# Three reorderings in a two-block transformer kernel: attention's logarithms, the rows of a norm boundary, and one modulation sum

## The diff under test

The attention part writes the logarithms of pairs 1 to 3 into tiles 78 to 81, where the squares stood, and the wait for the previous pair's scaling moves from the logarithm to the exponential; a small logarithm stands before the wait for the sums. DVE scales the next pair's unrotated rows (`nope_scaled`) before its splits, and folds the squares after the softmax's scaling. At a boundary the pieces 0 and 2 are written to H in two parts of two tiles, piece 2 comes before piece 1, and TensorE waits for the first part only before the first product. The last modulation sum before the first boundary is transposed by TensorE between the token halves of the last `w_out` unit.

```diff
--- before.py
+++ after.py
@@ -107,6 +107,9 @@
 PIECES = [(0, 0), (1, 0), (0, 1), (1, 1), (2, 0), (2, 1), (3, 0), (3, 1)]
 
 
+H_ORDER = (0, 2, 1, 3, 4, 5, 6, 7)
+
+
 DOWN_LAST = [(0, 0), (0, 1), (1, 0), (1, 1), (0, 2), (1, 2), (0, 3), (1, 3)]
 
 
@@ -181,7 +184,7 @@
 ADA_FIRST = ADA_BEFORE + sum(ADA_IN_W_IN.values())
 
 
-SUM_IN_W_OUT = {9: 6, 17: 7, 26: 8, 31: 9}
+SUM_IN_W_OUT = {9: 6, 17: 7, 26: 8}
 ROW_TURN_IN_W_OUT = 6
 
 
@@ -297,6 +300,7 @@
 
         xhat, x_turned, xt_in, mc_done = sem("xhat"), sem("x_turned"), sem("xt_in"), sem("mc_done")
         ft_in, h_tb, x_half = sem("ft_in"), sem("h_tb"), sem("x_half")
+        ft_two, h_two = sem("ft_two"), sem("h_two")
 
         act_chain, dve_chain, pool_chain = sem("act_chain"), sem("dve_chain"), sem("pool_chain")
 
@@ -660,8 +664,10 @@
                 q, tb = PIECES[n]
                 act.wait_ge(x_turned, 8 * k - 4 + n + 1)
                 if n >= 4:
-                    act.wait_ge(h_tb, 8 * (k - 1) + n - 4 + 1)
+                    act.wait_ge(h_tb, 8 * (k - 1) + H_ORDER.index(n - 4) + 1)
                 for t in range(4):
+                    if n in (0, 2) and t == 2:
+                        ins.then_inc(ft_two, 1)
                     ins = nc.scalar.activation(FT[n % 4][:, t, :], PAIR[pairs[q % 2]][:, tb, t * P:(t + 1) * P],
                                                ACT.Identity, scale=MC[:, 4 * q + t:4 * q + t + 1],
                                                bias=MOD[:, shift + 4 * q + t:shift + 4 * q + t + 1])
@@ -952,21 +958,26 @@
             def head_squares(hp):
                 if hp:
                     act.wait_ge(hd_ss, hp)
+                if hp >= 2:
+                    act.wait_ge(hd_rt, hp)
                 nc.scalar.activation(tiles(78, 2), tiles(8 + 2 * hp, 2), ACT.Square).then_inc(hd_sq, 1)
                 nc.scalar.activation(tiles(80, 1), tiles(16 + hp, 1), ACT.Square).then_inc(hd_sq, 1)
                 nc.scalar.activation(tiles(81, 2), tiles(2 * hp, 2), ACT.Square).then_inc(hd_sq, 1)
 
             def head_log(hp):
 
+                if hp:
+                    nc.scalar.activation(SM[:, 12:13], TINY, ACT.Ln)
                 act.wait_ge(hd_ss, hp + 1)
+                nc.scalar.activation(tiles(78 if hp else 73, 4), flat("CCAA"[hp]), ACT.Ln, bias=TINY, scale=1.0 / 192)\
+                    .then_inc(hd_ms, 1)
+
+            def head_exp(hp):
+
+                act.wait_ge(hd_ms, hp + 1)
                 if hp:
                     act.wait_ge(hd_scaled, hp)
-                nc.scalar.activation(tiles(73, 4), flat("CCAA"[hp]), ACT.Ln, bias=TINY, scale=1.0 / 192).then_inc(hd_ms, 1)
-
-            def head_exp(hp):
-
-                act.wait_ge(hd_ms, hp + 1)
-                nc.scalar.activation(tiles(73, 4), tiles(73, 4), ACT.Exp, scale=-0.5).then_inc(hd_rt, 1)
+                nc.scalar.activation(tiles(73, 4), tiles(78 if hp else 73, 4), ACT.Exp, scale=-0.5).then_inc(hd_rt, 1)
 
             split([(lat_ev, 1)], src=R, first=1)
             for n in range(7):
@@ -1220,14 +1231,18 @@
                 nc.vector.tensor_scalar(x_hat_of(k)[:, tb, q * 512:(q + 1) * 512], X[:, tb, q * 512:(q + 1) * 512],
                                         RS[:, 2 * tb + 1:2 * tb + 2], None, ALU.mult).then_inc(xhat, 1)
 
-            def h_piece(k, n):
+            def h_piece(k, n, first=0, end=4):
 
                 q, tb = PIECES[n]
-                quad, cols = slice(4 * q, 4 * q + 4), slice(tb * P, (tb + 1) * P)
-                dve.wait_ge(ft_in, 8 * (k - 1) + n + 1)
-                step(nc.vector.tensor_copy(H[:, quad, cols], FT[n % 4]))
-                nc.vector.tensor_tensor(H[:, quad, T + tb * P:T + (tb + 1) * P], FT[n % 4],
-                                        H[:, quad, cols].bitcast(F32), ALU.subtract).then_inc(h_tb, 1)
+                quad, cols = slice(4 * q + first, 4 * q + end), slice(tb * P, (tb + 1) * P)
+                if end == 2:
+                    dve.wait_ge(ft_two, 2 * (k - 1) + n // 2 + 1)
+                else:
+                    dve.wait_ge(ft_in, 8 * (k - 1) + n + 1)
+                step(nc.vector.tensor_copy(H[:, quad, cols], FT[n % 4][:, first:end, :]))
+                nc.vector.tensor_tensor(H[:, quad, T + tb * P:T + (tb + 1) * P], FT[n % 4][:, first:end, :],
+                                        H[:, quad, cols].bitcast(F32), ALU.subtract)\
+                    .then_inc(h_two if end == 2 else h_tb, 1)
 
             def boundary(pair, k, freed, squares):
 
@@ -1239,19 +1254,21 @@
                 inverse(k, 0)
                 x_hat(k, 0)
                 last_half(pair, k - 1, 1, freed, end)
+                h_piece(k, 0, 0, 2)
                 x_hat(k, 1)
-                to_h(0)
+                h_piece(k, 0, 2, 4)
                 stats(k, 1, squares)
                 inverse(k, 1)
                 x_hat(k, 2)
                 lo()
+                x_hat(k, 3)
+                h_piece(k, 2, 0, 2)
+                h_piece(k, 2, 2, 4)
                 to_h(1)
-                x_hat(k, 3)
                 x_hat(k, 4)
-                to_h(2)
                 lo()
+                to_h(3)
                 x_hat(k, 5)
-                to_h(3)
                 lo()
                 x_hat(k, 6)
                 x_hat(k, 7)
@@ -1687,9 +1704,9 @@
                 nc.vector.tensor_scalar(SM[:, 0:4], SM[:, 0:4], -1.0, None, ALU.mult).then_inc(s_dve, 1)
                 if hp < 2:
                     rope_gains(hp + 2)
+                if hp < 3:
+                    nope_scaled(hp + 1)
                 lo(2 if hp else 1)
-                if hp < 2:
-                    fold_squares(hp + 2)
                 dve.wait_ge(p_act, hp + 1)
                 step(nc.vector.reciprocal(SM[:, 8:12], SM[:, 4:8]))
                 for a in range(2):
@@ -1697,8 +1714,9 @@
                         n = 8 + 2 * a + qb
                         ins = nc.vector.tensor_scalar(SC[:, a, k0:k1], SC[:, a, k0:k1], SM[:, n:n + 1], None, ALU.mult)
                 ins.then_inc(p_dve, 1)
+                if hp < 2:
+                    fold_squares(hp + 2)
                 if hp < 3:
-                    nope_scaled(hp + 1)
                     rope_scaled(hp + 1)
                 merge_b(hp)
                 lo(2)
@@ -1795,7 +1813,7 @@
                 used.at += last and counted
 
             def by_tokens(pair, src, k0, first, before=lambda tb: None, middle=lambda: None,
-                          counted=True):
+                          counted=True, second=lambda tb: None):
 
 
                 used, o, js = c.all[pair], PAIR[pair], [ring(c.sub.at + i)[0] for i in range(2)]
@@ -1808,6 +1826,8 @@
                             if i == 1:
                                 middle()
                             pe.wait_ge(lo_done, c.sub.value(i + 1) - native_before(c.sub.at))
+                        if i == 1:
+                            second(tb)
                         for k in range(2):
                             kk = k0 + 2 * i + k
                             hi_x = src[:, kk, tb * P:(tb + 1) * P]
@@ -1843,9 +1863,10 @@
                             stay_warm(pairs[1], 8)
                         else:
                             turn(k, 3, pairs)
-                        pe.wait_ge(h_tb, base + 2 * tb + 1)
-
-                    by_tokens(pair, src, 0, True, before, lambda: turn(k, 2, pairs))
+                        pe.wait_ge(h_two, 2 * (k - 1) + tb + 1)
+
+                    by_tokens(pair, src, 0, True, before, lambda: turn(k, 2, pairs),
+                              second=lambda tb: pe.wait_ge(h_tb, base + tb + 1))
                     turn(k, 4, pairs)
                     turn(k, 5, pairs)
                     begin = 2
@@ -1967,7 +1988,7 @@
                         then[s]()
                 used.at += last
 
-            def native_by_tokens(pair, src):
+            def native_by_tokens(pair, src, middle):
 
 
                 w = [raw_of(c.sub.at + s) for s in range(2)]
@@ -1979,6 +2000,7 @@
                             ins.then_inc(pe_sub, 1)
                     if tb == 0:
                         ins.then_inc(pe_tb, 1)
+                        middle()
                 c.sub.at += 2
                 c.all[pair].at += 1
 
@@ -2127,9 +2149,7 @@
                 if n in (6, 7):
                     pe.wait_ge(yf_quad, n - 5)
                 if n == 15:
-                    native_by_tokens(pair, src)
-                    for at in (30, 31):
-                        w_out_after(at)
+                    native_by_tokens(pair, src, lambda: ada_turn((ACC, G)[1]))
                 else:
                     native(pair, src, q, q == 2, q == 1, "T", {s: lambda at=2 * n + s: w_out_after(at) for s in range(2)})
             ffn(1, True, mod_at(0, 5))
```

## The program it belongs to

```python
ada = (c_act @ w_ada + b_ada)[:, None, :]
sh1, sc1, gt1, sh2, sc2, gt2 = jnp.split(ada, 6, axis=-1)
h = _rms(x, g_norm1) * (1 + sc1) + sh1
...
k = jnp.concatenate([k_nope, k_pe_h], axis=-1)
q = _rms(q, g_q_head)          # 8 heads of 128 + 64
k = _rms(k, g_k_head)
q = jnp.concatenate([q[..., :128], _rope(q[..., 128:], pos)], axis=-1)
k = jnp.concatenate([k[..., :128], _rope(k[..., 128:], pos)], axis=-1)
y_a = _mla_attention(q, k, v)  # softmax(q k / sqrt(192)), causal
...
x = x + gt1 * (merged @ w_out)
h2 = _rms(x, g_norm2) * (1 + sc2) + sh2     # a boundary: norm, then the next product
gate, up = jnp.split(h2 @ w_ffn_in, 2, axis=-1)
x = x + gt2 * ((jax.nn.silu(gate) * up) @ w_ffn_out)
```

## Baseline

| | us |
|---|---|
| time, median of 3 runs | 2530.14 (2529.48 to 2530.22) |
| the profiled execution: its own time | 2528.01 |
| the profiled execution: its span | 2526.3 |
| TensorE matmul busy | 2445.6 (97%) |
| TensorE weight load busy | 2004.5 (79%) |
| DVE busy | 1791.6 (71%) |
| ScalarE busy | 1081.9 (43%) |
| GpSimd busy | 222.4 (9%) |
| mean granted TensorE clock | 0.991 of full speed |

### Profiler output for the unedited kernel

How to read it: one execution, slowest core, us unless ns; L and a number is a source line. 1 busy time by engine, 2 the same in 40 slices (tenths; PEclk the granted TensorE clock), 3 DMA queues, 4 the chain that set the end, 5 groups by cost and what they waited for, 6 DMA issues and landing times.

```text
span 2526.3 us, 30539 instructions
## 1 busy us (share of the span) xinstructions
PE 2445.6 (97%) x11620; PEld 2004.5 (79%) x11620; DVE 1791.6 (71%) x1739; ACT 1081.9 (43%) x1240; POOL 222.4 (9%) x397
## 2 busy tenths in 40 slices
PE   4899999999999999999999999899999999999999
PEld 3679448888888888879997778778888888888887
DVE  6878877888888888778785446765688555555565
ACT  2035125444444444464346557544544444444443
POOL 4412210111111111001110000000011000000000
PEclk8899999999999999999999999999999999999999
DMA  9999996898899888648985554355598555555654
GB/s 367 382 337 356 403 347 215 311 327 314 314 319 329 315 319 326 203 153 286 342 286 167 167 167 150 102 199 187 197 328 287 184 195 187 191 191 188 210 185 150
DMA packets 291262, 643.01 MB, mean 255 GB/s; under 512 B 21883, under 2 KB 34749, under 8 KB 290269
## 3 DMA queue, kind: packets, MB, share of 16 engines
q1 hardware_dynamic: 234512, 436.45, 50.9%
q0 software_dynamic: 56096, 205.02, 21.7%
q10 hardware_dynamic: 556, 0.18, 0.0%
HBM read 639.47 MB, written 2.13 MB: 254 GB/s over the span
## 4 chain that ended last, share of the span: by engine, by line
PE 84%; DVE 6%; DMA 5%; ACT 4%; issue 1%; POOL 0%; DVEq 0%; ACTq 0%; POOLq 0%
PE PS L1765 82%; DMA R<-in_w_ada 5%; DVE R L1082 2%; ACT WHI L576 1%; DVE WLO L1062 1%; PE PS L1991 1%; PE PS L1886 1%; PE PS L1917 0%; PE PS L1907 0%; ACT L939 0%; ACT L584 0%; DVE R L1630 0%; ACT L931 0%; ACT L964 0%; ACT L929 0%
## 5 line engine op out<-in xcount | busy, mean ns | idle before, releaser
L1062 DVE TENSOR_TENSOR WLO<-RAW,WHI 128x1024 fp32r<-128x1024 f32 x760 | 929.3, 1224 | 612.4 <-ACT WHI L576 610.1
L576 ACT ACTIVATE WHI<-RAW 128x1024 fp32r<-128x1024 f32 x760 | 805.1, 1061 | 1120.9 <-PE PS L1765 1105.2
L1765 PE MATMUL PS<-WHI,H 128*128 128x512 f32 x4064 | 1263.1, 392 | 8.4 <-DVE WLO L1062 5.0
L1765 PEld LDWEIGHTS PS<-WHI,H 128*128 128x128 f32 x4064 | 754.9, 188 | 177.3 <-DVE WLO L1062 15.9
L1765 PE MATMUL PS<-WLO,H 128*128 128x512 f32 x2032 | 791.9, 390 | 0.0
L1082 DVE SCALAR_TENSOR_TENSOR R<-R,CA 128x1024 f32<-128x1024 f32 x326 | 417.2, 1280 | 41.4 <-DMA R<-in_w_ada 34.6
L1765 PEld LDWEIGHTS PS<-WLO,H 128*128 128x128 f32 x2032 | 381.4, 188 | 80.9
L1765 PE MATMUL PS<-WHI,HID 128*128 128x512 f32 x1280 | 395.3, 390 | 0.0
L510 POOL DMA_DIRECT2D R<-in_w_ada x284 | 150.2, 529 | 1595.3 <-DVE R L1079 557.5
L1765 PEld LDWEIGHTS PS<-WHI,HID 128*128 128x128 f32 x1280 | 239.3, 188 | 49.1
L1765 PE MATMUL PS<-WLO,HID 128*128 128x512 f32 x640 | 249.1, 389 | 0.0
(11 more groups left out here) (231 smaller groups left out, 1237.0 us busy)
## 6 DMA issues: line engine op xcount, KB each, us to landing
R<-in_w_ada POOLq DMA_DIRECT2D x348, 512.0 KB, 6.7
RAW<-in_w_in SPq DMA_DIRECT2D x88, 1024.0 KB, 5.7
RAW<-in_w_ffn_in SPq DMA_DIRECT2D x88, 1024.0 KB, 5.0
RAW<-in_w_ffn_gate SPq DMA_DIRECT2D x44, 1024.0 KB, 6.9
RAW<-in_w_ffn_up SPq DMA_DIRECT2D x44, 1024.0 KB, 5.3
RAW<-in_w_ffn_down SPq DMA_DIRECT2D x44, 1024.0 KB, 8.6
RAW<-in_w_ffn_out SPq DMA_DIRECT2D x44, 1024.0 KB, 5.0
RAW<-in_w_out SPq DMA_DIRECT2D x32, 1024.0 KB, 6.8
```

The lines of the kernel that those rows point to most:

```text
L576: nc.scalar.activation(WHI[j][:, :, :], RAW[slot][:, 2 * half:2 * half + 2, :], ACT.Copy)\
L1062: nc.vector.tensor_tensor(WLO[j][:, :, :], RAW[slot][:, 2 * half:2 * half + 2, :], WHI[j][:, :, :].bitcast(F32), ALU.subtract).then_inc(lo ...
L1765: return nc.tensor.matmul(o, a, b, start=start, stop=stop, skip_group_check=True)
```

## On the chip

Run time stayed within half a per cent, down by 0.37%.

| | before | after |
|---|---|---|
| time, median of 7 runs, us | 2529.48 (2526.7 to 2530.22) | 2519.86 (2518.37 to 2522.44) |
| the profiled execution: its own time | 2528.01 | 2519.40 |
| its span | 2526.3 | 2517.7 |
| mean granted TensorE clock | 0.991 | 0.992 |

The ratio is 0.9963, with a 95% interval of 0.9953 to 0.9973. By the medians 9.6 us are gone. The profiled pair differs by 8.6 us.

A forecast was written before the change was run, and what follows sets the result against it. TensorE was taken to bound the kernel (2445.6 of 2526.3 us busy), so only its waits could be won. 2530.1 - 4.0 - 1.5 + 1.2 = 2525.8, stated as 2525.6 us for the clock, range 2523.4 to 2527.8.

The forecast's parts named there:

- Attention's waits: Attention: two 3.1 us waits of the scores for a logarithm shrink, winning 1.5 and 2.5 us, together 4.0.
- The step that failed first: Whole kernel: TensorE is busy 2445.6 of 2526.3 us, so only its waits can be won.
- the first boundary's term: First boundary: with its transposes between the token halves, the modulation's reduction starts about 1.5 us earlier, winning 1.5 us.
- the clock here: First boundary: TensorE's half clock may return sooner, so the forecast was put at 2525.6 instead of 2525.8 us.
- the two-tile parts: Boundaries: second token block starts 0.8 to 0.9 us sooner, but later piece 5 takes that back; 1.2 us lost.
- The prediction's worst case: Later splits and piece 5 stall TensorE 2 us at each of three boundaries, attention's 4.0 is eaten: 2531 us.

## Review

### Why the kernel became faster by twice what was predicted

The forecast was 2525.6 us, 4.5 below the 2530.1 known then. The main cause of the 9.6 us (2529.48 to 2519.86 by the medians) is attention's part: the logarithm no longer waits for the previous pair's scaling. Alone this part took 2520.34 us against 2529.64, a gain of 4.8 to 11.9 us by the interval of the ratio. In the profiled pair it is 7.3 of 8.6 us: 4.2 in shorter waits, and 3.1 because TensorE no longer runs the next scores (the products of queries and keys) at half its clock.

**Attention's waits were read rightly.** The prediction said that the logarithm, no longer held by the previous pair's scaling, starts behind the copy of the weights of the softmax, that DVE's later split of a weight half costs 1.0 us first, and that 1.5 and 2.5 us are won in the second and third pairs, 4.0 together. Measured were 1.0 for the split (a wait of 1.20 us for it in place of 0.27), 1.7 net in the second pair and 2.6 in the third, 4.2 to 4.3.

**The step that failed first: it took the scores behind the waits as work of a fixed length.** It said that only TensorE's waits can be won, but TensorE's busy time fell as well, by 5.1 us with the same 11620 instructions. The two groups of scores took 4.66 and 4.96 us before and 3.29 after, by the same 18 recorded instructions. The rows were in the trace: a granted clock of 0.63 and 0.51 at 1587 to 1591, right after TensorE had stood idle for 3.07 us. With the waits left as long as they were and filled with transposes and products that nobody needs, the scores took 3.29 us, and the kernel 2525.73 us against 2529.64. That points to the idle time in front of them as the cause. It is not the data: behind unfilled waits of the same length the same scores took 3.29 us in four of eight cases. The Trainium skill says (TensorE: Matmul & The Clock Gate, Part 1) that the array runs either at its full clock or at half of it, by how busy TensorE has been; by that rule, the stretches here at 0.50 and 1.00 are the two levels, and the trace agrees.

**Second, the first boundary's term was mis-sized.** The prediction let the modulation's reduction start 1.5 us earlier. It starts 3.5 us earlier: the transposes now stand ahead of the second token half of the last `w_out` unit, and that half takes 3.60 us, all of which used to stand ahead of the reduction. Of the 3.5 us 3.1 are won; for the other 0.4 DVE now waits for ScalarE's high part of the next weight, whose transfer lands only then. With this part alone the boundary shrank from 75.4 to 71.4 us. The prediction had mentioned the clock here, and gave it 0.2 us; with most of the idle time filled by 17 more warm-up transposes and nothing else changed the boundary took 74.4, so in the profiled pair the clock is worth 1.0. In an execution with idle work in attention alone the clock fell here too, and the boundary took 74.7, which would make it 0.3.

**Third, the two-tile parts cost what was said, and partly by another way.** A boundary normalises X in eight pieces, which TensorE turns in order. The prediction charged 1.2 us because piece 5 is now normalised behind two pieces of rows and one split. TensorE waits 1.26 us for it in the first boundary of after. It left out that piece 1 is normalised behind the first half of piece 0 now: with this part alone the turn of piece 1 in the third boundary waits 1.39 us instead of 0.32. In the changed kernel the parts cost 0.6 us in the first boundary (72.0 against 71.4 with the moved sum alone), 0.3 in the second and 0.7 in the third, 1.6 in all; alone they gave 2529.49 against 2529.64 us, a ratio of 0.9997 to 1.0016.

With the right terms the sum is 4.2 + 3.1 in attention, 3.1 + 1.0 in the first boundary, less 1.6: 9.8 us. The profiled pair shows 8.6, with 1.1 us of difference in stretches that the change doesn't touch. The two amounts of the clock are those of one profiled execution; the last section tells how far they vary. The prediction's worst case is added up wrongly, though nothing rests on it: three stalls of 2 us, attention's 4.0 gone and 1.5 won at the first boundary give 2534.6 us from 2530.1, and 2532.2 if the two-tile parts win 0.8 at each boundary, not 2531.

What is not settled: how much of the clock's 3.1 us an average execution of the kernel before loses in attention. Four of eight waits of that length were followed by slow scores, which would make it about half, 1.5 us. The filled waits gained more (3.9 us by the medians, with an interval of 0.8 to 5.8), but that interval holds both.

### What to carry to other kernels

When a wait of TensorE is long, look at how long the instructions behind it take, and compare them with the same instructions elsewhere in the trace: here a wait of 3.1 us could cost 4.4 to 4.8. Where a reduction or another engine's work needs only a short TensorE step, put that step ahead of TensorE's last long block rather than behind it; the gain can be nearly the length of the block (3.1 of 3.5 us here), not only that of the wait that shows (1.6), until something else, here a weight's transfer, comes last. Putting a part of one piece first to let a consumer start early only pays if no other consumer waits for what it displaces.

### What the runs showed of the hardware

The fall to half clock behind a wait of about 3.1 us is not certain. In four kernels whose attention waits were as before (3.04 to 3.08 us), the scores behind them were slow in four of eight cases: both in before, none with the sum moved, one each with the two-tile parts and with the longer warm-up. Behind 0.48 us they were never slow (0 of 4), nor behind the filled waits (0 of 2). In the first boundary, with an idle 1.6 us, ten transposes and an idle 2.7 us, the clock fell in four of four profiled executions; with the last gap down to 1.4 or 0.84 us in none of three, and in the two with 1.4 us the first gap was gone too. This may be a part of why single runs of the same kernel spread: 2521.25 to 2529.42 us with only the sum moved, 2518.37 to 2522.44 in after, where no such long wait is left in attention. It is not shown to be all of it, as the two waits in attention account for 3.1 of 8.2 us. The Trainium skill calls the moment of such a change run-variable (TensorE: Matmul & The Clock Gate, Part 1), and these runs agree: the second group of eight transposes in the first boundary took 1.69, 1.71, 1.32 and 1.04 us in the four executions in which the clock fell there.

A table load took 1.28 us each time. In after it starts 0.02 us after the copy ends (copy 1580.86 + 0.81, load 1581.69), so that a small logarithm of 0.20 us in front of the wait for its data hides the load. The Trainium skill gives the load 1283 ns (ScalarE: Activation LUTs, What ACT_TABLE_LOAD costs), and the trace agrees with that figure.
